# Steps of matrix products placed between the matmuls of a gated recurrence and of a state space scan

### Which function is being tuned?

```python
def pool_hgrn_mixer(h_lat, h_ctx, w_in, w_out, pool_w, pool_scale, lb, onorm_g, need_ctx):
    ...
    u_l, q_l, zf_l, zb_l, v_l, g_l = project(h_lat)          # h @ w_in, split; also for h_ctx
    k_lf, lf_lf = gate(zf_l, lb_f)                           # f = lb + (1-lb)*sigmoid(z); 1-f, log f
    ...
    o_lf, _ = hgrn_scan(q_l, k_lf, v_l, lf_lf, s_f)          # forward and, flipped, backward
    ...
    def readout(o_sum, g, u):
        o = rmsnorm(o_sum, onorm_g).reshape(Bn, Ln, HG_WIDTH).astype(g.dtype) * jax.nn.silu(g)
        return jnp.concatenate([multiscale_pool(u, pool_w, pool_scale), o], axis=-1) @ w_out

def _mamba2_mixer(h, w_in, conv_w, conv_b, dt_bias, a_log, d_skip, norm_w, w_out):
    zxbcdt = h @ w_in.astype(h.dtype)
    z = zxbcdt[..., :SSM_D_INNER]
    xbc = jax.nn.silu(_causal_depthwise_conv(xbc, conv_w) + conv_b.astype(h.dtype))
    ...
    y = _ssd_chunked(xs, dt, a, b_in, c_in)
    y = y + xs.astype(jnp.float32) * d_skip.astype(jnp.float32)[:, None]
    y = y.reshape(bsz, seq, SSM_D_INNER) * jax.nn.silu(z.astype(jnp.float32))
    yg = y.reshape(bsz, seq, SSM_N_GROUPS, SSM_D_INNER // SSM_N_GROUPS)
    yg = yg * lax.rsqrt(jnp.mean(yg * yg, axis=-1, keepdims=True) + GATED_NORM_EPS)
    return (yg.reshape(bsz, seq, SSM_D_INNER) * norm_w) @ w_out
```

### Which lines change?

In the recurrence, keys and queries of head 0 go to buffers of their own and are computed before the input product is evacuated; TensorE's first matmuls wait for all but its last two tiles. Two matmuls of the pooling stand ahead of level 3 instead of after the sum. `OutGemm` gets `led` and `lead`: steps of its first two output tiles that the stage before issues itself: in the recurrence 4 + 1 + 9 steps in the last round, in the state space stage 16 in the last group. The gate product runs one tile ahead: tile 1 is issued between the first rows, group g does tiles 2g+2 and 2g+3, and the last group's gates are multiplied earlier. Some roundings on GpSimd wait for a later point, and the banks of the two output products are reassigned.

```diff
 class OutGemm(Phase):
+                self.after = after or {}
+                self.led, self.led_steps = led, iter([(t, k) for t in range(led) for k in range(kt if parts > 1 else kt - 1)])
 ...
+                    if c in self.after:
+                        pool.wait_ge(*self.after[c])
                     nc.gpsimd.tensor_tensor(lo, raw, hi.bitcast(f32), ALU.subtract).then_inc(split_done, 1)
 ...
+                    if t < self.led and part < self.parts - 1:
+                        continue
 ...
-                    for k in range(self.kt):
+                    k0 = self.kt - 1 if t < self.led and self.parts == 1 else 0
+                    for k in range(k0, self.kt):
 ...
+            def lead(self, pe, steps):
+                for _ in range(steps):
+                    t, k = next(self.led_steps)
+                    n = self.chunk0 + t
+                    if k == 0:
+                        pe.wait_ge(split_done, RAW + n + 1)
+                    pe.wait_ge(*self.k_gate(k))
+                    for (hi, lo), dst in ((self.rhs(k), self.out(t)),) + (((self.ctx_rhs(k), self.ctx_out(t)),) if self.ctx_rhs else ()):
+                        nc.tensor.matmul(dst, w_hi[n % SPL][:, k], hi, start=k == 0, stop=False)
+                        nc.tensor.matmul(dst, w_hi[n % SPL][:, k], lo, start=False, stop=False)
+                        last = nc.tensor.matmul(dst, w_lo[n % SPL][:, k], hi, start=False, stop=False)
+                    if k == self.kt - 1:
+                        last.then_inc(chunk_done, 1)
 ...
 def z_evac_act(g, act, i, a):
+            if a == 4:
+                hg.keys(act, 0)
 ...
-        hg_q = [[arena(f"hg_q{b}{d}", [P, TA], (6 * b + 3 * d) * K) for d in range(2)] for b in range(2)]
+        hg_q = [[arena(f"hg_q{b}{d}", [P, TA], (6 * b + 3 * d if b else 132 + 3 * d) * K) for d in range(2)] for b in range(2)]
 ...
 class Hgrn(Phase):
             def pe(self, pe):
-                pe.wait_ge(*self.gate)
+                pe.wait_ge(self.gate[0], self.gate[1] - 2)
 ...
+                    if h == 0:
+                        pe.wait_ge(*self.gate)
                     if h < HEADS:
                         level(h, 1)
 ...
                     if t >= 0:
+                        if h == HEADS:
+                            self.product.lead(pe, 4)
                         tail_o(t, 0)
                     if h < HEADS:
+                        for g in TAIL_POOL.get(h, ()):
+                            tail_pool(g)
                         level(h, 3)
 ...
+                    if h == HEADS:
+                        self.product.lead(pe, 1)
                     if t >= 0:
                         tail_sum(t)
                     if h < HEADS:
-                        for g in TAIL_POOL.get(h, ()):
-                            tail_pool(g)
                         level(h, 5)
                         level(h, 6)
+                self.product.lead(pe, 9)
                 pe.wait_ge(*self.freed("sum", HEADS - 1))
 ...
-                dve.wait_ge(*self.gate)
                 queries(0)
+                dve.wait_ge(*self.gate)
 ...
 class Ssd(Phase):
             def pool(self, pool):
+                    if g == 0:
+                        split(2)
                     if g + 1 < NG:
-                        split(2 * g + 2)
-                        split(2 * g + 3)
+                        split(2 * g + 3, upto(self.xdd, 2 * g + 4))
+                    if g + 2 < NG:
+                        split(2 * g + 4)
 ...
                 row(0, 0)
+                gate_product(2)
                 head(0)
                 for hh in range(1, 4):
+                    gate_product(2)
                     row(0, hh)
+                def fill(g, steps):
+                    if g + 1 < NG:
+                        gate_product(steps)
+                    else:
+                        self.out.lead(pe, steps)
 ...
-                    gate_product(1)
+                    fill(g, 1)
 ...
                     carried(g, 0)
-                    if more:
-                        gate_product(2)
+                    fill(g, 2 if more else 4)
                     carried(g, 1)
-                    if more:
-                        gate_product(1)
+                    fill(g, 1 if more else 4)
 ...
             def act(self, act):
+                    if g + 1 == NG:
+                        sigmoid(2 * g + 1)
                     if g:
                         norm(g - 1)
 ...
             def dve(self, dve):
                     if g + 1 < NG:
                         tokens(g + 1)
                         decayed(g + 1)
+                    else:
+                        gates(g)
                     if g:
                         scale(g - 1)
-                    z_scaled(2 * g + 1)
+                    z_scaled(2 * g + 2)
 ...
-                    z_scaled(2 * g + 2)
+                    z_scaled(2 * g + 3)
 ...
-                     k_gate=lambda k: upto(hg.pool_lo, 4) if k < 4 else upto(hg.mix_lo, k - 3), banks=(0, 1, 2), ctx_banks=(3, 4, 5))
+                     k_gate=lambda k: upto(hg.pool_lo, 4) if k < 4 else upto(hg.mix_lo, k - 3), banks=(0, 1, 4), ctx_banks=(2, 3, 5), led=2)
 ...
-                                bank_gate_at=1, k_gate=lambda k: upto(s.lo, k + 1), banks=(0, 4, 5, 7)))
+                                bank_gate_at=2, k_gate=lambda k: upto(s.lo, k + 1), banks=(7, 0, 4, 5), led=2,
+                                after={1: upto(s.w, 4 * NG), 2: s.y_tile(NG - 1, 1)}))
```

More of the change, by code:

```diff
@@ L223, in __init__ @@
                          peel=(), gate=None, gate_k=None, gate_c=None, rows=None, table=None, hi_act=False, side=None, gate_ctx=None,
-                         early=None, free_k=None, third=None):
+                         early=None, free_k=None, third=None, first_after=0):
                 super().__init__()
-                self.third = third
+                self.third, self.first_after = third, first_after
                 self.side, self.gate_ctx, self.early, self.free_k = side or Side(), gate_ctx, early, free_k
@@ L315, in turn @@
                         pe.wait_ge(mm_free, self.tile0 + self.per * i + n + 1 + NBANK - self.per)
+                        if isinstance(i, int) and i == 0 and n == 0 and self.first_after:
+                            pe.wait_ge(mm_free, self.tile0 + 1 + NBANK - self.per + self.first_after)
                         both = self.ctx_rhs is not None and self.per * a + n >= self.ctx_from
@@ L393, in __init__ @@
             def __init__(self, w, parts, kt, rhs, tail, gate=None, k_gate=None, bank_gate=None, banks=(4, 5, 7, 0), t=TL,
-                         ctx_rhs=None, ctx_banks=(), side=None, hi_act=False, bank_gate_at=3):
+                         ctx_rhs=None, ctx_banks=(), side=None, hi_act=False, bank_gate_at=3, led=0, after=None):
                 super().__init__()
+                self.after = after or {}
+                self.led, self.led_steps = led, iter([(t, k) for t in range(led) for k in range(kt if parts > 1 else kt - 1)])
                 self.t, self.ctx_rhs, self.ctx_banks, self.side = t, ctx_rhs, ctx_banks, side or Side()
@@ L463, in pe @@
                                                 stop=kk == self.parts * self.kt - 1)
-                    for k in range(self.kt if self.ctx_rhs else 0):
+                    for k in range(k0, self.kt if self.ctx_rhs else 0):
                         hi, lo = self.ctx_rhs(k)
@@ L1355, in dve @@
                     sig(nc.vector, nc.vector.scalar_tensor_tensor(u[:, LAT], s_lat, 0.5 / half, u[:, LAT], ALU.mult, ALU.subtract), self.ready)
-        hg_q = [[arena(f"hg_q{b}{d}", [P, TA], (6 * b + 3 * d) * K) for d in range(2)] for b in range(2)]
-        hg_k = [[arena(f"hg_k{b}{d}", [P, TA], (12 + 6 * b + 3 * d) * K) for d in range(2)] for b in range(2)]
+        hg_q = [[arena(f"hg_q{b}{d}", [P, TA], (6 * b + 3 * d if b else 132 + 3 * d) * K) for d in range(2)] for b in range(2)]
+        hg_k = [[arena(f"hg_k{b}{d}", [P, TA], (12 + 6 * b + 3 * d if b else 138 + 3 * d) * K) for d in range(2)] for b in range(2)]
         hg_t = arena("hg_t", [P, 2, TA], 24 * K)
@@ L1417, in __init__ @@
                     if h < n:
+                        for g in TAIL_POOL.get(h, ()):
+                            use(3, "pool", g)
                         use((7 * h + 3) % 2, "level", h, 3)
@@ L1422, in __init__ @@
                     if h < n:
-                        for g in TAIL_POOL.get(h, ()):
-                            use(3, "pool", g)
                         use((7 * h + 5) % 2, "level", h, 5)
@@ L1576, in pe, with keys @@
                     if h < HEADS:
-                        for g in TAIL_POOL.get(h, ()):
-                            tail_pool(g)
                         level(h, 5)
                         level(h, 6)
+                self.product.lead(pe, 9)
                 pe.wait_ge(*self.freed("sum", HEADS - 1))
-            def act(self, act):
[L1585 to L1590, removed]
```

(66 more changed lines are left out.)

### What does the profiler show before the change?

The page is one execution under the profiler, slowest core; times in us unless marked ns, Lnnn a source line. Parts: engine busy times, 40 slices in busy tenths (PEclk is TensorE's granted clock), DMA queues, the critical chain, the costliest instruction groups (busy, mean ns, idle before and its releaser), DMA issues.

```text
span 3348.0 us, 41512 instructions
## 1 busy us (share of the span) xinstructions
PE 3202.6 (96%) x15832; PEld 2616.3 (78%) x15832; DVE 1596.3 (48%) x2380; ACT 915.2 (27%) x1662; POOL 1666.9 (50%) x880
## 2 busy tenths in 40 slices
PE   7999889999999999999989999899999998999998
PEld 3888768888899756788867867688888877888886
DVE  5877648722232763211047567525541365745521
ACT  3122221111353353111022245322211223732210
POOL 1540035666787404466645633366666664056664
PEclk9999999999999999999999999999999999999999
DMA  5530025642454201233222211133332222023332
GB/s 213 190 138 14 1 82 189 247 133 92 139 182 153 63 1 57 71 99 106 96 66 76 94 38 45 39 94 94 94 111 91 88 89 77 1 88 94 94 108 69
DMA packets 84552, 319.30 MB, mean 95 GB/s; under 512 B 9200, under 2 KB 10864, under 8 KB 83376
## 3 DMA queue, kind: packets, MB, share of 16 engines
q1 hardware_dynamic: 84400, 317.20, 29.0%
HBM read 315.06 MB, written 2.10 MB: 95 GB/s over the span
## 4 chain that ended last, share of the span: by engine, by line
PE 83%; DVE 9%; issue 3%; ACT 3%; POOL 1%; DMA 1%; SPq 0%; DVEq 0%; POOLq 0%; ACTq 0%
PE two L332 15%; PE two L334 15%; PE two L333 15%; PE two L460 7%; PE two L462 7%; PE two L461 7%; PE two L2091 1%; PE two L2071 1%; PE two L2214 1%; PE two L2662 1%; PE two L1487 1%; PE two L1490 1%; PE two L2239 1%; PE two L2664 1%; PE two L2663 1%
## 5 line engine op out<-in xcount | busy, mean ns | idle before, releaser
L332 PE MATMUL two<-h_hi,w_hi 128*128 128x512 f32 x2152 | 855.6, 398 | 12.1 <-DVE c_acc L2387 6.5
L334 PE MATMUL two<-h_hi,w_lo 128*128 128x512 f32 x2152 | 843.2, 392 | 0.0
L333 PE MATMUL two<-h_lo,w_hi 128*128 128x512 f32 x2056 | 804.3, 391 | 0.0
L283 POOL TENSOR_TENSOR w_lo<-w_raw,w_hi 128x1024 fp32r<-128x1024 f32 x299 | 735.6, 2461 | 33.4 <-ACT w_hi L356 10.2
L281 POOL TENSOR_SCALAR w_hi<-w_raw 128x1024 fp32r<-128x1024 f32 x279 | 295.3, 1058 | 778.1 <-issue 400.5
L332 PEld LDWEIGHTS two<-h_hi,w_hi 128*128 128x128 f32 x2152 | 405.3, 188 | 104.5 <-DVE c_acc L2387 7.7
L439 POOL TENSOR_SCALAR w_hi<-w_raw 128x1408 fp32r<-128x1408 f32 (+1 forms) x106 | 134.5, 1269 | 693.4 <-PE two L462 459.7
L334 PEld LDWEIGHTS two<-h_hi,w_lo 128*128 128x128 f32 x2152 | 404.8, 188 | 92.7
L333 PEld LDWEIGHTS two<-h_lo,w_hi 128*128 128x128 f32 x2056 | 387.0, 188 | 83.6 <-issue 1.4
L441 POOL TENSOR_TENSOR w_lo<-w_raw,w_hi 128x1408 fp32r<-128x1408 f32 (+1 forms) x112 | 338.9, 3027 | 10.5 <-ACT w_hi L497 1.7
L460 PE MATMUL two<-hid_hi,w_hi 128*128 128x512 f32 x704 | 276.4, 393 | 0.0
(11 more groups left out here) (507 smaller groups left out, 5590.1 us busy)
## 6 DMA issues: line engine op xcount, KB each, us to landing
w_raw<-w_f0u SPq DMA_DIRECT2D x88, 512.0 KB, 3.5
row_raw<-ada SPq DMA_DIRECT2D x48, 512.0 KB, 5.2
w_raw<-w_ssm SPq DMA_DIRECT2D x48, 512.0 KB, 3.5
w_raw<-w_f0d SPq DMA_DIRECT2D x32, 704.0 KB, 4.0
w_raw<-w_f1u SPq DMA_DIRECT2D x44, 512.0 KB, 3.5
w_raw<-w_f2u SPq DMA_DIRECT2D x44, 512.0 KB, 3.5
w_raw<-w_f3u SPq DMA_DIRECT2D x44, 512.0 KB, 3.5
ada_raw<-ada SPq DMA_DIRECT2D x32, 512.0 KB, 3.6
```

Of the source, the lines that this page charges most:

```text
L283: nc.gpsimd.tensor_tensor(lo[:, 0:self.kt], w_raw[j][:, 0:self.kt], hi[:, 0:self.kt].bitcast(f32), ALU.subtract).then_inc(split_done, 1)
L332: nc.tensor.matmul(dst, w_h[:, k], hi, start=kk == 0, stop=False)
L333: nc.tensor.matmul(dst, w_h[:, k], lo, start=False, stop=False)
L334: last = nc.tensor.matmul(dst, w_l[:, k], hi, start=False, stop=kk == self.parts * self.kt - 1)
```

### What were the times without the change?

| what | value |
|---|---|
| profiled execution, its own time | 3349.8 us |
| span of that execution | 3348.0 us |
| PE busy | 3202.6 us (96%) |
| DVE busy | 1596.3 us (48%) |
| POOL busy | 1666.9 us (50%) |
| recurrence, 255 to 410 us: PE, DVE busy; granted clock | 136.84, 117.99 us; 0.96 |
| state space stage, 1936 to 2136 us: PE, DVE busy; granted clock | 190.30, 140.32 us; 0.98 |
| its last stretch, 2136 to 2150 us: PE, DVE busy; granted clock | 7.26, 9.81 us; 0.76 |
| one rounding of a weight tile on POOL: w_hi, w_lo | 1058, 2461 ns |

### What was expected?

TensorE's queue of matmuls was taken to bound the kernel except in idle holes at both ends of two stages. Recurrence 13 us and state space 13 less 2 sum to 24: 3349 to 3325 us, range 3314 to 3338.

### Did it help?

Faster: a run takes 1.1% less time than it did.

The kernel takes 3310.39 us with the change (median of 4 runs, 3309.51 to 3312.40) against 3349.16 us before (4 runs, 3346.74 to 3350.19): ratio 0.9886, 95% interval 0.9869 to 0.9903.

What follows compares the result with a forecast made beforehand.

Steps and rivals of the forecast that it cites:

- The mechanism that the prediction named: Both ends of recurrence and state space stage: product work moved into TensorE's idle holes shortens the end directly; 24 us.
- the prediction's first step: Outside both ends of the two stages, TensorE's own queue of matmuls bounds the kernel; no gain was counted there.
- 25 us if the gate product found its weights late: State space stage: waits for w_lo 2.46 and w_hi 1.06 us in seven groups; 3357 us, chance of slower 0.03.
- 13 us forecast: Recurrence: about 9 us from filled waits (5 + 3.3 - 0.9 + 2) plus 4 us of clock.
- a share of 4 for the clock: Recurrence: granted clock of 0.96 over 155 us costs up to 6 us; 4 counted as regained.
- a hole of 3.3 us, overfilled by 0.9, and two waits of 1: Recurrence's end: four steps of about 1.0 us overfill the hole before the last head; ten more cover the 1 us waits.
- 11 us forecast: State space stage, both ends: 13 us together, less 2 for the later head.
- about the 4 that were forecast: State space start: eight gate steps of 0.69 us between the first rows, about 4 of 5.5 us absorbed in three waits.
- the 2 us taken off for a later head: State space stage: a loss of 2 us for the later head, subtracted from 13.
- 5.5 of filled time, 3 of clock, 1 of a shorter chain on VectorE: Last state space group: eight output steps fill 5.5 us of holes, clock returns some 3, earlier gates shorten VectorE's chain by 1.

### Why was the prediction wrong: what stood outside the holes?

The prediction was faster, 3349 to 3325 us, with 3314 to 3338 as its range. Measured were 3310.39 us, 38.8 us below the kernel before and 3.6 us below the range. By the spans of the traces (39.2 us in all) the recurrence with its output product gave 16.2 us, both ends of the state space stage with its output product 13.8, that stage's groups 0 to 6 in the middle 7.2, and the rest of the kernel 2.0. The mechanism that the prediction named held, and gave some 25 of the 39.2 us (7.25 from the recurrence's earlier start, 4.2 from the product steps in its last round, and the 13.8): work laid in TensorE's idle time shortens the end by about that time, and by some of the clock. With eight output steps put back behind the last norm of the state space stage the kernel took 3317.43 us, 7.0 us more; with eight gate steps put back ahead of that stage's first rows it took 3316.83 us, 6.4 us more. What failed is the prediction's first step, that between the ends of the two stages TensorE's own queue of matmuls bounds the kernel, so that nothing is to be gained there.

**Main cause of the miss: a term of 6 to 7 us that was set to nothing.** Before, TensorE waited seven times 1.0 us in the state space stage, once in each of the groups 1 to 7, for `s_w`, an operand that VectorE makes. VectorE came late because the multiply just ahead, the first that decays the carried state, took 2.59 us instead of 0.41. In the group whose timeline was read it began 0.38 us after a GpSimd subtraction (2.69 us, the remainder of a weight tile) and ended 0.28 us after it. The change lets that subtraction wait until VectorE has made `x_dd`, an operand of the next group. With this wait alone added to the kernel before, the kernel took 3343.03 instead of 3349.18 us (interval of the ratio 0.9971 to 0.9989), groups 0 to 6 fell from 188.2 to 181.8 us, and their six waits for `s_w` were gone; the change without the wait took 3318.01 us and 187.7 us for the groups. The Trainium skill, SBUF — State Buffer, section "Who interferes with whom", says that a VectorE instruction with two SBUF inputs contends with a GpSimd instruction that reads SBUF, that their shared ports are an exclusive lock, and that the order of issue decides which of the two is blocked. The trace agrees: the multiply has both inputs in SBUF, began second, and its 2.59 us end with the subtraction's. The seventh wait, in group 7, is gone after the change too; there the change holds a subtraction of the output product in the same way, which was not run by itself.

The list of TensorE's waits in that stage had the 7.0 us as its largest entry, and the prediction passed it over. Of the roundings on GpSimd it saw only a danger: 25 us if the gate product found its weights late. After the change TensorE waits nowhere for a weight in the state space stage.

**Recurrence: 13 us forecast, 16.2 measured in the trace.** The earlier start gives 7.25 us up to head 1 (the 5.0 us wait, and first matmuls that take 2.84 instead of 4.86 us); forecast were 5 and a share of 4 for the clock. The product steps in the last round were forecast at 4.4 us (a hole of 3.3 us, overfilled by 0.9, and two waits of 1) and a share of the clock. With these steps put back into the output product the kernel took 3313.85 us, not clear of the change's time, and its trace shows 4.2 us more. The steps fill 5.4 us of waits, but bring a new one of 2.6 us for `w_lo`: GpSimd can round the third weight tile only when the last step of the first tile has freed its buffers, at 406.3 us after the change. The term that was missing is the pooling moved ahead of level 3: 4.8 us between head 1 and the last sum, measured in the kernel without these product steps. There a wait of 2.1 us for the pooling's `mix_lo` and two of 1.05 us of its matmuls are gone; the moved pooling was not run alone.

**Both ends of the state space stage: 11 us forecast, 13.8 measured.** The start grew by 1.0 us while taking in 5.5 us of gate steps, so 4.5 us were absorbed, about the 4 that were forecast; the 2 us taken off for a later head were not lost. Group 7 and the output product are 14.8 us shorter, 5.5 of them the gate steps that left; the 9.3 us that remain were forecast at 9.5 (5.5 of filled time, 3 of clock, 1 of a shorter chain on VectorE). The split was off: put behind the norm the eight steps cost 6.3 us in the trace, so about 3 us, net, came from the shorter chain and the seventh wait.

So, by the spans, of the 15.2 us between 24 and 39.2 the middle groups are 7.2 (6.4 to 6.7 of them the held subtraction), the recurrence 3.2 and the ends of the state space stage 2.8. The other 2.0 are not explained. Of them 1.7 lie behind the state space stage's output product, where the change only lets the next product's first tile wait for one more freed bank, and TensorE shows no wait for it. That stretch took 1103.4 us before, but 1103.6 in the kernel whose only difference from the change is the missing product steps in the recurrence, so it does not follow the edit.

### What carries over to other kernels?

An engine at 96% busy still has small waits that repeat, and their list belongs in the sum: seven times 1.0 us was more than the largest single hole, 6.4 us. When a change delays work on an idle engine, look for what another engine does at that moment, and compare the shortest and the longest time of one and the same instruction there: 0.41 and 2.59 us, both in the trace of the kernel before, would have pointed to the conflict before any experiment. Independent matmuls laid in an idle stretch returned here about that stretch and some of the clock that would have fallen in it, less what they delay on the chain beside them (1.6 us in one place) and less a wait for operands that now come free later (2.6 us in another).

### What did the runs show of the hardware?

VectorE's multiply of 128x256 with both inputs in SBUF takes 0.41 us alone and up to 2.60 us beside a GpSimd subtraction of 128x1024 (2.4 to 2.7 us). The time in which it is held counts as busy: groups 0 to 6 show 131.7 us of VectorE before and 119.3 us with the subtraction moved, for the same 208 instructions.

The granted clock of TensorE was at its half level in and behind idle stretches. Before the change it was 0.50 from the second carried-state product of group 7, behind a wait of 3.02 us, through the hole of 6.44 us and the last norm (2144.2 to 2157.1 us), and 1.00 in the 5.9 us after. With steps in these holes it was 1.00 up to the last norm and 0.61 in the 4.3 us from there. Eight carried-state matmuls took 2.08 us behind the wait and 1.06 us where steps filled it.
